# First block of a streaming trunk: norms from the feature-major x, two weight strips in eight slices, and a fifth strip ahead of the first gates

## The diff under test

- The token-major rows of block 0 are no longer loaded or squared. ScalarE squares each feature-major tile of x into `ra_odd`, VectorE adds the eight tiles, and TensorE multiplies the sum with ones, 128 tokens at a time, to get one sum per token (job `c1`), inside strip 2. The diagonals and the spread follow as before, also inside strip 2.
- Strips 0 and 1 come as eight slices of 128 by 256, alternating with the tiles of x on the two queues that issue them, and each slice is split and used by itself: the products of strips 0 and 1 run side by side (`project_pair`). The table load for the square root stands ahead of them, and 16 matmuls of ones with ones stand ahead of the first product.
- Strip 4 is projected before the gates of heads 0 to 2; the gates of head 3 stand inside strip 5, where they stood inside strip 4.

```diff
...
+WARM = 16
...
 MIXER = (("ga", 0, KT), ("gb", 0, KT), ("xb", 0, KT), ("a", 0, AHEAD), ("y", 0, KT), ("a", AHEAD, KT), ("b", 0, KT), ("o", 0, KT))
+def first_of(p):
+    return 5 if p == 1 else 4 * p
 def pe_order():
-    out = [("xa", 0), ("xa", 1), ("n1", 0), ("xa", 2), ("xa", 3)]
+    out = [("xa", 0), ("xa", 1), ("c1", 0), ("n1", 0), ("xa", 2), ("xa", 3), ("xa", 4)]
     for p in range(1, QUADS + 1):
         for n in range(4 * p - 4, 4 * p):
             out += [("gr", n), ("gi", n)]
         if p < QUADS:
-            for n in range(4 * p, 4 * p + 4):
+            for n in range(first_of(p), 4 * p + 4):
                 out.append(("xa", n))
                 if n % KT == 0:
                     out.append(("n1", n // KT))
...
 AT = {name: n for n, name in enumerate(STRIPS)}
 NE = len(EARLY)
-RAWS = EARLY[:2] + [("t", 0, q) for q in range(4)] + EARLY[2:] + [("t", b, q) for b in range(1, NB) for q in range(4)] + LATER
+PAIR = 2
+RAWS = EARLY + [("t", b, q) for b in range(1, NB) for q in range(4)] + LATER
 RAW_AT = {name: n for n, name in enumerate(RAWS)}
+def loads(r):
+    return r // RAW + (r % RAW >= PAIR)
 def strip_end(s, i):
...
             return dm[:, 8 * v + k, :]
+        def pair_raw(k):
+            return wraw[:, 0:PAIR, :].rearrange("p s c -> p (s c)")[:, PAIR * P * k:PAIR * P * (k + 1)]
+        def pair_strips(v, k):
+            return ring[:, 0:PAIR, v, k * P:(k + 1) * P]
         def hidden_part(f):
             if f == FT - 1:
...
         def _(sp):
             def raw(n):
-                if n >= RAW:
-                    sp.wait_ge(raw_used[n % RAW], n // RAW)
+                if loads(n) > 1:
+                    sp.wait_ge(raw_used[n % RAW], loads(n) - 1)
+                elif n >= RAW:
+                    sp.wait_ge(pair_lo, KT // PAIR * (n % RAW + 1))
                 name = RAWS[n]
-                src = dt[4 * name[1] + name[2]] if name[0] == "t" else dw[AT[name]]
+                src = dt[4 * (name[1] - 1) + name[2]] if name[0] == "t" else dw[AT[name] - PAIR]
                 sp.dma_start(wraw[:, n % RAW, :], src).then_inc(raw_in[n % RAW], 16)
             def load_x(b, k):
...
                 sp.dma_start(x[:, k, :], dx[b, k]).then_inc(x_in[k], 16)
             sp.dma_start(cst[:], dcst).then_inc(consts_in, 16)
-            load_x(0, 0)
-            for k in range(2, KT):
+            for k in range(0, KT, 2):
                 load_x(0, k)
-            for n in range(1, RAW):
+                sp.dma_start(pair_raw(k + 1), dp[k + 1]).then_inc(pair_in[k + 1], 16)
+            for n in range(PAIR, RAW):
                 raw(n)
             sp.dma_start(eye[:], deye).then_inc(eye_in, 16)
             sp.dma_start(init[:], dinit).then_inc(tables_in, 16)
             sp.dma_start(tab[:], dtab).then_inc(tables_in, 16)
-            for n in range(RAW, 7):
-                raw(n)
+            raw(RAW)
             sp.dma_start(gw[:], dgw).then_inc(gates_in, 16)
-            for n in range(7, NE + 4):
+            for n in range(RAW + 1, NE):
                 raw(n)
             for b in range(1, NB):
                 for q in range(4):
...
             def weights(name):
                 r = RAW_AT[name]
-                pe.wait_ge(raw_used[r % RAW], r // RAW + 1)
+                if r < PAIR:
+                    pe.wait_ge(pair_lo, KT)
+                else:
+                    pe.wait_ge(raw_used[r % RAW], loads(r))
                 return strip(name)
             def product(out, wh, wl, c, vh, vl, first, last):
...
                     mm = nc.tensor.matmul(out, wt[:, c * P:(c + 1) * P], v, start=(first and q == 0), stop=(last and q == 2))
                 return mm
-            def full(name, w, vh, vl, width, before=(), late=None, between=None):
+            def full(name, w, vh, vl, width, before=(), inside=()):
                 wh, wl = weights(w)
                 free(name)
                 for k in range(KT):
-                    if between == k:
-                        gates(late)
+                    for job in dict(inside).get(k, ()):
+                        job()
                     for sm, v in dict(before).get(k, ()):
                         pe.wait_ge(sm, v)
                     mm = product(bank(name)[:, 0:width], wh, wl, k, vh(k), vl(k), k == 0, k == KT - 1)
...
             def each(hi, lo, first):
                 return {k: ((hi, first + k + 1), (lo, first + k + 1)) for k in range(KT)}
-            def project(n, late=None, between=None):
+            def project_pair():
+                for k in range(KT):
+                    pe.wait_ge(pair_hi, k + 1)
+                    pe.wait_ge(xn_hi, k + 1)
+                    for s in range(PAIR):
+                        nc.tensor.matmul(bank(("xa", s))[:, 0:W], strip(("xa", s))[0][:, k * P:(k + 1) * P], xh[:, k, :], start=k == 0, stop=False)
+                    pe.wait_ge(xn_lo, k + 1)
+                    for s in range(PAIR):
+                        nc.tensor.matmul(bank(("xa", s))[:, 0:W], strip(("xa", s))[0][:, k * P:(k + 1) * P], xl[:, k, :], start=False, stop=False)
+                    pe.wait_ge(pair_lo, k + 1)
+                    for s in range(PAIR):
+                        mm = nc.tensor.matmul(bank(("xa", s))[:, 0:W], strip(("xa", s))[1][:, k * P:(k + 1) * P], xh[:, k, :], start=False, stop=k == KT - 1)
+                        if k == KT - 1:
+                            mm.then_inc(ready, 1)
+            def project(n, inside=()):
                 full(("xa", n), ("xa", n % KT), lambda k: xh[:, k, :], lambda k: xl[:, k, :], W,
-                     each(xn_hi, xn_lo, n) if n % KT == 0 else (), late, between)
+                     each(xn_hi, xn_lo, n) if n % KT == 0 else (), inside)
             def column_sum(kind):
                 pe.wait_ge(sq_summed, sq_index(kind, KT))
                 free((kind, 0))
                 nc.tensor.matmul(bank((kind, 0))[:, 0:OWN], ones[:], tot[:], start=True, stop=True).then_inc(ready, 1)
+            def token_sums():
+                pe.wait_ge(x_summed, KT - 1)
+                for q, c in enumerate(PART):
+                    mm = nc.tensor.matmul(bank(("c1", 0))[:, 2 * q:2 * q + 2], ra_odd[:, 0, c:c + P], ones[:, 0:2], start=True, stop=True)
+                mm.then_inc(ready, 1)
             def spread(b):
...
                     nc.tensor.matmul(bank((s, n))[:, 0:W], gw[:, h, q, :], ic[:, h, :], start=True, stop=True).then_inc(ready, 1)
             pe.wait_ge(setup, 1)
-            for p in range(QUADS + 1):
-                if p == 1:
-                    pe.wait_ge(gates_in, 16)
-                if p:
-                    for n in range(4 * p - 4, 4 * p - 1):
-                        gates(n)
+            for _ in range(WARM):
+                nc.tensor.matmul(ps[:, 7, 0:P], ones[:], ones[:], start=True, stop=True)
+            project_pair()
+            project(2, {2: (token_sums,), 5: (lambda: spread(0),)})
+            project(3)
+            project(4)
+            pe.wait_ge(gates_in, 16)
+            for p in range(1, QUADS + 1):
+                for n in range(4 * p - 4, 4 * p - 1):
+                    gates(n)
                 if p < QUADS:
-                    for n in range(4 * p, 4 * p + 4):
-                        project(n, 4 * p - 1, (None if n > 4 * p or p == 0 else KT - 1 if p % 2 else KT - 2))
-                        if n == 1 or n and n % KT == 0:
+                    first, late = first_of(p), functools.partial(gates, 4 * p - 1)
+                    for n in range(first, 4 * p + 4):
+                        project(n, {KT - 1 if p % 2 else KT - 2: (late,)} if n == first else ())
+                        if n % KT == 0:
                             spread(n // KT)
             def own_x(hi):
...
             def split_hi(n):
                 r = RAW_AT[STRIPS[n]]
-                act.wait_ge(raw_in[r % RAW], 16 * (r // RAW + 1))
+                act.wait_ge(raw_in[r % RAW], 16 * loads(r))
                 if n >= NE:
                     act.wait_ge(ready, strip_end(*slot_of(STRIPS[n])[1]))
                 A(strip(STRIPS[n])[0], wraw[:, r % RAW, :], ACT.Copy).then_inc(w_hi, 1)
...
             def token_square(b, q):
                 r = RAW_AT[("t", b, q)]
-                act.wait_ge(raw_in[r % RAW], 16 * (r // RAW + 1))
+                act.wait_ge(raw_in[r % RAW], 16 * loads(r))
                 v = wraw[:, r % RAW, :]
                 A(v, v, ACT.Square, accum_out=ss[:, 0, 4 * b + q:4 * b + q + 1]).then_inc(raw_used[r % RAW], 1)
             def token_roots(b):
                 for q in range(4):
                     r = RAW_AT[("t", b, q)]
-                    act.wait_ge(raw_used[r % RAW], r // RAW + 1)
+                    act.wait_ge(raw_used[r % RAW], loads(r))
                 A(ss[:, 1, 4 * b:4 * b + 4], ss[:, 0, 4 * b:4 * b + 4], ACT.Sqrt, bias=epsc[:, 0:1], scale=1.0 / D).then_inc(token_root, 1)
             def norms(b):
...
                 act.wait_ge(d_done, k + 1)
```

(49 more changed lines are left out.)

## The program it belongs to

```python
xn = x * rsqrt(mean(x * x, -1) + EPS) * norm1_g
x_a, x_b, g_a, g_b = split(xn @ w_in)                 # 1024 x 4096
c_a = conv_b + sum(conv_w[k] * shifted(x_a, k) for k in range(4))
r = sigmoid(einsum('bthi,hij->bthj', heads(c_a), w_r) + b_r)
i = sigmoid(einsum('bthi,hij->bthj', heads(c_a), w_i) + b_i)
a = exp(8 * r * log_sigmoid(lam))
h = scan(a, sqrt(1 - a * a) * i * c_a)                # h = a * h + b, along time
merged = sigmoid(g_a) * (h @ w_br_a) + sigmoid(g_b) * (pool(x_b) @ w_br_b)
x = x + merged @ w_out
x = x + (silu(g) * u) @ w_down                        # [g | u] = rmsnorm(x) @ w_gu
```

## Where the time went without the edit

| | |
|---|---|
| median of 3 runs | 627.12 us (625.78 to 669.19) |
| span of the profiled execution | 630.1 us (cores 621.5 to 630.1) |
| PE busy, whole span | 603.1 us (96%) |
| DVE busy, whole span | 484.3 us (77%) |
| ACT busy, whole span | 394.7 us (63%) |
| first product of TensorE | 9.57 us |
| PE busy from 20 to 24 us | 1.64 us, DMA share 0.95 |
| DVE busy from 28 to 40 us | 10.72 of 12 us |
| DVE busy from 80 to 100 us | 19.69 of 20 us |

### One profiled run, no edit

How to read it: one execution, slowest core, us unless ns; L and a number is a source line. 1 busy time by engine, 2 the same in 40 slices (tenths; PEclk the granted TensorE clock), 3 DMA queues, 4 the chain that set the end, 5 groups by cost and what they waited for, 6 DMA issues and landing times.

```text
span 630.1 us, 10745 instructions; the slowest of 8 cores (621.5 to 630.1 us)
## 1 busy us (share of the span) xinstructions
PE 603.1 (96%) x3948; PEld 570.3 (91%) x3948; DVE 484.3 (77%) x866; ACT 394.7 (63%) x597; POOL 31.6 (5%) x117
## 2 busy tenths in 40 slices
PE   3799999999999999999999999999999999999993
PEld 3679789899898897899999989999999999999993
DVE  4397999998998899997979987887666666644533
ACT  5579898888897877869674454565444454544420
POOL 4100011010010100100000000000000000000000
PEclk9899999999989899998989989999899999999997
DMA  8949702512422000245476386554655555545502
GB/s 235 295 126 282 199 3 67 134 43 67 103 72 69 0 1 2 68 134 154 140 247 191 109 240 193 173 196 136 204 187 177 177 191 172 194 137 169 178 1 69
DMA packets 28563, 87.19 MB, mean 138 GB/s; under 512 B 3424, under 2 KB 9952, under 8 KB 28384
## 3 DMA queue, kind: packets, MB, share of 16 engines
q1 hardware_dynamic: 27648, 85.23, 43.8%
q10 hardware_dynamic: 864, 1.28, 0.8%
HBM read 85.26 MB, written 1.24 MB: 137 GB/s over the span
## 4 chain that ended last, share of the span: by engine, by line
PE 68%; DVE 18%; DMA 4%; issue 4%; ACT 4%; SPq 1%; DVEq 0%; ACTq 0%
PE ps L344 62%; PE ps L384 5%; DVE ic L753 4%; DVE ring L691 4%; DMA wraw<-dw 4%; DVE a L849 1%; DVE ra L810 1%; DVE tb L734 1%; DVE xl L699 1%; DMA wraw<-dt 1%; PE ps L376 1%; SPq L246 1%; DVE ic L792 1%; DVE ic L746 1%; ACT dm L557 1%
## 5 line engine op out<-in xcount | busy, mean ns | idle before, releaser
L344 PE MATMUL ps<-xh,ring 128*128 128x414 f32 (+2 forms) x1296 | 310.0, 332 | 10.6 <-DVE xl L699 10.2
L344 PEld LDWEIGHTS ps<-xh,ring 128*128 128x128 f32 x1296 | 227.9, 197 | 17.1 <-issue 14.2
L344 PE MATMUL ps<-xl,ring 128*128 128x264 f32 (+2 forms) x720 | 209.7, 322 | 0.0
L691 DVE TENSOR_TENSOR ring<-wraw,ring 128x1024 fp32r<-128x1024 f32 x124 | 149.8, 1218 | 23.4 <-ACT ring L464 23.3
L344 PE MATMUL ps<-yh,ring 128*128 128x264 f32 x848 | 159.2, 288 | 1.3 <-DVE xl L1043 1.3
L464 ACT ACTIVATE ring<-wraw 128x1024 fp32r<-128x1024 f32 x124 | 128.4, 1048 | 20.5 <-DMA wraw<-dw 20.1
L344 PEld LDWEIGHTS ps<-yh,ring 128*128 128x128 f32 x848 | 134.7, 192 | 1.5 <-DVE ring L691 1.5
L344 PEld LDWEIGHTS ps<-xl,ring 128*128 128x128 f32 x720 | 132.6, 197 | 3.7 <-issue 3.2
L344 PE MATMUL ps<-yl,ring 128*128 128x264 f32 x424 | 121.8, 287 | 0.0
L344 PEld LDWEIGHTS ps<-yl,ring 128*128 128x128 f32 x424 | 81.8, 193 | 0.0
L753 DVE SCALAR_TENSOR_TENSOR ic<-tb,cst,ic 128x414 f32<-128x414 f32 x120 | 77.4, 645 | 3.6
(11 more groups left out here) (132 smaller groups left out, 545.3 us busy)
## 6 DMA issues: line engine op xcount, KB each, us to landing
wraw<-dw SPq DMA_DIRECT2D x123, 512.0 KB, 3.9
wraw<-dt SPq DMA_DIRECT2D x20, 512.0 KB, 5.0
x<-dx SPq DMA_DIRECT2D x39, 207.0 KB, 3.9
gw<-dgw SPq DMA_DIRECT2D x1, 1024.0 KB, 10.2
dy<-ra SPq DMA_DIRECT2D x4, 132.0 KB, 2.2
dy<-ra ACTq DMA_DIRECT2D x4, 132.0 KB, 2.5
wraw<-dw ACTq DMA_DIRECT2D x1, 512.0 KB, 5.8
x<-dx ACTq DMA_DIRECT2D x1, 207.0 KB, 6.8
```

The lines of the kernel that those rows point to most:

```text
L344: mm = nc.tensor.matmul(out, wt[:, c * P:(c + 1) * P], v, start=(first and q == 0), stop=(last and q == 2))
L691: V.tensor_tensor(lo, wraw[:, r % RAW, :], hi.bitcast(f32), SUB).then_inc(raw_used[r % RAW], 1)
```

## Forecast, written ahead of the run

Bound by hand-overs, not one engine; the finish of gates 3 sets the end. 28.2 + 4.5 + 18.5 + about 0.8 gives 52.0 us against 47.57; plus 3.5 passed on gives 630.5 us, 8 in 10 between 624 and 636.

## On the chip

Run time went up by 0.84%.

| | before | after |
|---|---|---|
| median time (4 runs each) | 626.45 us | 631.44 us |
| ratio to before | | 1.0084, 95% interval 1.0067 to 1.0102 |
| span of the profiled execution, slowest core | 630.1 us | 629.3 us |
| norms of block 0 are copied (start, mean of 8 cores) | 26.66 us | 26.84 us |
| the same, range over the cores | 24.68 to 28.10 us | 26.29 to 27.66 us |

The kernel is 5.0 us slower by the medians and 5.3 us by the ratio. Runs of the kernel before that fell in a slower state of the chip, such as the one of 669.19 us, are left out of every ratio here, but not out of the medians. The two profiled spans say nothing of the change: each is a single execution, and in the one before the slowest core's mean granted clock was 0.958, against 0.977 after (0.92 to 0.95 between 100 and 400 us, against 0.98 to 1.00). The lower rows are read from every core's timeline.

The account below looks back on a forecast made before the run.

Parts of the forecast that it names:

- The norms of block 0 are not earlier, since eight slices cost as much as the loads and squares that go: Kernel start: ScalarE needs 1.4 to 1.7 us a slice behind two table loads; first drain at 28 to 29 us, before 28.43.
- TensorE idles about 3 us ahead of strip 3, as its low part stands behind the first convolution: Ahead of strip 3: its low part waits behind VectorE's convolution of strip 0, 4.5 us after the first drain; TensorE idles about 3 us.
- The lower clock after that gap costs about 0.8 us: TensorE behind the idle time ahead of strip 3: a lower granted clock adds about 0.8 us before gates 3 finish.
- Gates 3 finish 18.5 us of work behind the start of strip 3, at 52.0 us: TensorE's strips 3, 4, gates 0 to 2, strip 5 up to gates 3, gates 3: 18.5 us, ending at 52.0 against 47.57.
- Most of that delay is passed on, 3.5 of 4.4 us: ScalarE's decays start later with gates 3; the dense VectorE stretch behind them passes most on, plus 3.5 us at the end.
- The other side: strip 4 fills a real gap, and 3 us are gained: Slices run at the transfers' pace, first drain by 24 us, strip 4 fills a gap: about 3 us gained, 624; no separate chance.

## Looking back

### Why the prediction was right in its direction, and which terms were off

**The main cause.** The fifth strip (strip 4) ahead of the first gates makes the gates of block 0 late, and everything of the first quad of heads on ScalarE and VectorE follows them. Gates 3, the last of that quad, finished at 52.68 us, where they had finished at 46.86, and VectorE went on behind ScalarE's roots at 65.75 us, where it had done so at 59.93 (means of 8 cores). The time rose by 5.0 us, from 626.45 to 631.44, or by 5.3 us by the ratio of 1.0084 (1.0067 to 1.0102). With the fifth strip put back behind the gates and all the rest of the change kept, the kernel took 626.29 us (ratio 0.9998, 0.9981 to 1.0014); with only the fifth strip moved in the kernel before, it took 632.18 us (ratio 1.0083, 1.0063 to 1.0103). So the order is the loss, and the slices, the new norms and the warm-up together come to nothing that can be measured. It is not gates 3 alone: with the fifth strip still in front, but gates 3 right behind the gates of heads 0 to 2, the kernel took 629.15 us (ratio 1.0048, 1.0030 to 1.0066), since ScalarE still started on the quad as late as in the changed kernel.

**The forecast** was 630.5 us, plus 3.5 over the 627.12 known then, and the direction and the mechanism were right. By the ratio it was 1.8 us too low: 1.4 us since gates 3 were 5.8 us late on average and not 4.4, and 0.4 us since 5.3 of these 5.8 us reached the end and not about four fifths. Step by step:

- *The norms of block 0 are not earlier, since eight slices cost as much as the loads and squares that go.* Right as to the outcome. It was put down to ScalarE at 1.4 to 1.7 us a slice and a second table load; ScalarE took 1.27 and VectorE 1.40 us, so VectorE set the pace. The first drain was put at 28 to 29 us and came at 27.25 on the profiled core, a size that was off by 1 us. Over 8 cores the norms came at 26.84 us for 26.66. What did change is the spread: 24.68 to 28.10 us before, 26.29 to 27.66 after.
- *TensorE idles about 3 us ahead of strip 3, as its low part stands behind the first convolution.* Right: 3.6 us, on all 8 cores.
- *The lower clock after that gap costs about 0.8 us.* This is the term that was mis-sized most. On the profiled core the clock was granted at 0.50 from 32 to 36 us; strips 3 and 4 took 11.72 us, and 9.59 with the gap filled by products of ones, so it cost 2.1 us. Over the 8 cores it was 1.5 us on average, nothing on core 5 and 2.4 us on two cores. The 0.8 was not worked out from a row. The kernel with the gap filled had a ratio of 1.0050 (1.0033 to 1.0067) instead of 1.0084.
- *Gates 3 finish 18.5 us of work behind the start of strip 3, at 52.0 us.* They finished at 53.01 on the profiled core. The first drain was 1 us earlier than the 28.2 us that the sum used, and from the start of strip 3 to the end of gates 3 it was 21.2 us, not 18.5 + 0.8 = 19.3: 1.3 us more for the clock, and 0.6 us since the sum took each strip at 4.5 us, the lower of its two figures.
- *Most of that delay is passed on, 3.5 of 4.4 us.* A little too low: of 5.8 us, the mean of 8 cores, 5.3 us reached the end. The discount had no row behind it. The changed kernel also has a wait of TensorE that the forecast left out, 3.7 us for VectorE's convolution of head 6, which stands behind the late roots (clock 0.77 from 70 to 80 us). It is not what made the delay larger: the kernel with the splits of strips 3 and 4 moved ahead had the same wait and a clock of 0.66 from 60 to 70 us, and took 626.49 us.
- *The other side: strip 4 fills a real gap, and 3 us are gained.* The gap can be filled: with the splits of strips 3 and 4 moved into idle time of ScalarE and VectorE, TensorE had no gap, gates 3 finished at 46.91 us and the kernel took 626.49 us (ratio 1.0002, 0.9989 to 1.0015). That takes back the loss and gains nothing: behind strip 4, gates 3 finished no earlier than in the kernel before (46.95 for 46.86 us, means of 8 cores), and TensorE, one strip ahead, then waited 3.7 us for the convolution of head 6.

**What the clock's rate looks like in the rows.** Four lines of TensorE's timeline of the changed kernel, two at the low and two at the full clock:

```profile
32.63 0.89 PE L371 MATMUL ps<-xh,ring 128*128 128x414 f32 x2
...
33.67 0.89 PE L371 MATMUL ps<-xh,ring 128*128 128x414 f32 x2
...
39.16 0.54 PE L371 MATMUL ps<-xh,ring 128*128 128x414 f32 x2
...
39.73 0.55 PE L371 MATMUL ps<-xh,ring 128*128 128x414 f32 x2
```

Three products lie between the two lines of each pair: 1.04 us at 1.2 GHz, 0.57 us at 2.4 GHz, so 0.347 and 0.190 us a product of 414 columns. The Trainium skill, "TensorE: Matmul & The Clock Gate", section "Wait — 56ns, not 53.3ns?", gives columns over 1.2 GHz for the low clock and columns over 2.4 GHz plus about 2.5 ns for the full one, an estimate of 0.345 and 0.175 us here. At the low clock the trace agrees; at the full clock it shows 0.015 us more a product.

### What to carry to other kernels

Work moved ahead of a hand-over is free only if the engine would have stood idle there in that very stretch; check that the operands of the moved work are ready in the gap, for here TensorE first stood idle 3.6 us for strip 3 and then did strips 3 and 4 while the gates could have run. Ask of each engine's list who waits for each entry: a strip of 4.8 us that nobody needed yet was put ahead of gates that open 13 us of ScalarE's and VectorE's chain. When a delay lands on a chain with little slack, forecast that nearly all of it reaches the end: here VectorE's delays of 5.8, 4.9 and 4.0 us cost 5.3, 5.2 and 3.1 us, while one of 1.0 us did not show in the time. Add the low clock behind a gap only where the chain runs through it, with its size read from the rows of all cores. And a wait of an engine on the page of the profile is a cause only if the time changes with it: the longest wait of TensorE was also there in a kernel that lost nothing.

### What the runs showed of the hardware

- After 3.6 us without work TensorE's clock was granted at 0.50 from 32 to 36 us on the profiled core of the changed kernel, and at 0.50 to 0.60 on six other cores, but at 1.00 on core 5, after the same wait. In the kernel with the fifth strip behind the gates, the strip of 24 products behind the gap took 7.24 us on its profiled core, where it took 4.77 with the gap filled by products of ones. The filler ran in time in which TensorE had nothing to do.
- The warm-up of the changed kernel ran 6.32 us from 1.07 us on, then TensorE waited 2.3 us for the first slice; from 8 to 12 us the granted clock was 0.72 all the same, so on this core the warm-up did not hold the clock up through the first products. On cores 1 and 4 the clock was 1.00 from 8 to 16 us. No run leaves out the warm-up alone.
- In the kernel before, which has no warm-up, three products took 1.03 to 1.04 us each time from 10.40 to 14.54 us on the profiled core, the rate of 1.2 GHz, though the granted clock of that stretch is given as 1.00. At the start of a trace the rate of the products is the surer sign (two lines of the timeline, then a window):

```profile
10.40 0.89 PE L344 MATMUL ps<-xh,ring 128*128 128x414 f32 x2
...
11.44 0.89 PE L344 MATMUL ps<-xh,ring 128*128 128x414 f32 x2
12.00:16.00 4.00, 4.00 (x15) 3.88 (x15) 2.56 (x5) 2.86 (x5) 3.23 (x10) 1.00 1.00 332
```

- A table load showed as 1.28 us. From the end of the exponential (6.96 + 0.21 = 7.17 us) to the first function of the new table (8.49 us) it was 1.32 us in all. The Trainium skill, "ScalarE: Activation LUTs", section "What ACT_TABLE_LOAD costs", has the same 1283 ns for the load and adds a drain of about 1380 ns to every switch; the trace agrees on the load, shows no such drain here, and the measurement decides.
